# Around the end of a top-k search on Trainium2: casts in its last steps, two banks, split small products, a second buffer for signed scores, and heads normalised on ScalarE

## The chip, the cores and the metric

The kernel runs on all 8 cores of one Trainium2 chip, the same program on each; each core computes 128 of the 1024 output tokens. The metric is the time of the slowest core on the device, in microseconds (us). The engines are PE (TensorE: matmul and transpose; PEld is its weight load), DVE (VectorE), ACT (ScalarE), POOL (GpSimd) and SP (SyncE, which issues the loads). PSUM, which the code calls `ps`, has eight banks (0 to 7).

## The reference, cut to what matters

Two layers run one after the other; the change touches the sparse attention of the first. For each query a score over all earlier positions is formed from 8 small index heads; the 256 best positions are kept, and 8 attention heads use only those.

```python
s = jnp.einsum('bqhd,bkd->bqhk', qib, ki)
score = jnp.einsum('bqhk,bqh->bqk', jax.nn.relu(s), wb)
score = jnp.where(causal, score, -jnp.inf)
_, sel = lax.top_k(score, k_top)                      # k_top = 256
c_sel = jax.vmap(lambda cb, ib: cb[ib])(c, sel)
logits = jnp.einsum('bqhd,bqkd->bqhk', qb, c_sel) * ATTN_SCALE
p = jax.nn.softmax(jnp.where(valid, logits, -jnp.inf), axis=-1)
return jnp.einsum('bqhk,bqkd->bqhd', p, c_sel)
```

Beside it the layer has two other mixers, gates (`sigmoid(g_raw + b_gate)`, 3 x 1024 columns), output projections and a feed-forward part; the second layer has its own mixers. Everything is fp32.

## The kernel before, in words

**Matmuls in three parts.** Each fp32 operand is split in a high part (a cast to a reduced fp32, `fp32r`) and a low part (the rest); a product is three matmuls, high-high, low-high and high-low (`three`, L595). Weights come as panels of 128 x 1024: SP loads them raw, in the order of their use, into 4 slots; ACT casts the high part (`high` and `prepare`, L1018), POOL or DVE subtracts to get the low part (L2051, L1408) into a ring of HOME = 4 slots. A cast therefore waits until PE has used the panel four before. `prepare(p)` casts all panels up to p; `ahead(key, by)` those up to `by` panels past a tile's own. SP's loads go in one order, with the load of `unseen` (a mask, 1 MB) set ahead of panel g2 6, where SP also waits for PE's tile wa 3.

**Tiles.** One tile of dense work (128 columns of a weight for 256 tokens) is one panel, 24 matmuls of 256 columns; its PSUM bank is then drained by ACT (a sigmoid for the gates, L1188) and DVE. The names are g0, g1, g2 (the three gates' columns), wc, wb, wo and so on.

**The search.** The 256th best score of each query is found bit by bit: 31 steps. In each, ACT counts the second query block by a Sign with an accumulator (L1210), DVE the first block by a comparison (L1657), and DVE forms the next candidate (`picked`, `cand`, L1668 and L1670). Before the search the scores are turned in sign in place. Dense tiles (`beside`) are placed in the steps on PE, with their drains.

**Behind the search** (the part that the change touches). Queries come in two blocks: b=0 with 912 keys and b=1 with 1040. DVE runs `choose(0, step)` (L1678 to 1724): sign back, threshold, equal scores, a running count of them, the mask. The 16 pairs of block and head are numbered n = 0 to 15, in four groups g of 4 heads (b = g // 2). For each n: `logits(n)` on PE, mask and row maximum on DVE (`mask`, L1743; for 1040 keys also L1748; L1752), exp with row sum on ACT (`exp`, L1225), reciprocal and normalising on DVE (`probabilities`, L1758, L1760). Then, per chunk r of 128 keys of a group (8, 8, 9 and 9 chunks), PE transposes four heads (`turn`, L786), ACT makes the high part `pt_hi` (`prob_high`, L1233), DVE the low part `pt_lo` (`prob_low`, L1765), and PE multiplies with the keys (`weigh`). `o_hi` and `o_lo` (L1256, L1792) take the group's result.

The last 16 key positions of the second block (`tail`) need 24 small products of 16 columns on PE, whose bank ACT copies to `tail_s` (L1216).

Sixteen dense tiles are kept back as **fillers**, g2 4 to 7, wc 0 to 3 and g1 0 to 7, all in PSUM bank 7, so that each waits for the drain of the one before. Three (FILL_FIRST) run after logits(0), logits(1) and the tail products; logits(2), logits(3) follow, then fillers up to FILL_NEXT = 5, then the groups. In group g, PE's code is turn(g,0), turn(g,1), and for each r: a filler where FILL_AT has one, turn(g, r+2), logits of the next group's head r, weigh(g, r). FILL_AT gives one to r = 0 to 6 of g=0, one to each of g = 1, 2 and 3; the last runs after the attention. In g=0 DVE also runs `choose(1, r)`, r = 0 to 7, one step per chunk.

**What sets the order.** Every engine runs its own instructions in the order in which the code is written, and waits on semaphores; there is no scheduler. So a place in the code is a place in the queue.

Of the kernel before, what the change touches and what calls it, by code (L numbers as in the profile page):

```python
# [101 lines left out]
FILL_BANK = 7  # L102
FILL_FIRST, FILL_NEXT = 3, 5
FILL_AT = [(0, r) for r in range(7)] + [(1, 0), (2, 0), (3, 3)]
# [15 lines left out]
STEP_BANK, TAIL_BANK = 2, 0  # L120
# [98 lines left out]
def build(nc, I, out, rb_scratch):  # L219
    with ExitStack() as ctx:  # L220
# [83 lines left out]
        unseen = place("unseen", [P, sum(KEYS)], F32, XH + 8 * D)  # L304
        tested_2 = place("tested_2", [P, KEYS[1]], F32, KI)
# [131 lines left out]
        logit_full, mask_part, masked, nm_done, exp_done, inv_done, prob_done = (sem(n) for n in ("logit_full", "mask_part", "masked", "nm_done", "exp_done", "inv_done", "prob_done"))  # L437
# [43 lines left out]
        def bank_of(key):  # L481
            return FILL_BANK if key in FILLERS else BANK_OF[key]

# [4 lines left out]
        CH0 = [sum(NCH[:g]) for g in range(5)]  # L488

# [27 lines left out]
        with nc.Block() as block:  # L517
            @block.sync
            def _(sp):
# [48 lines left out]
            def _(pe):  # L568
                def open_tile(key):

                    before = None
                    if key in FILLERS:
                        n = FILLERS.index(key)
                        if n == 0:
                            has_left(LAST_IN[FILL_BANK])
                        before = FILLERS[n - 1] if n else None
# [427 lines left out]
            def _(act):  # L1004
# [201 lines left out]
                for i in range(TOP_BIT + 1):  # L1206
# [3 lines left out]
                    act.activation(part(tested, 1), part(score, 1), ACT.Sign, bias=of(cand, 1), accum_out=of(count, 1)).then_inc(lead_done, 1)  # L1210
                    prepare(min(PANEL_AT["cb", 0] + 1 + PACE * i // 10, PANEL_AT["wa", 3] + 2))
# [3 lines left out]
                act.wait_ge(tail_full, 1)  # L1215
                act.copy(tail_s[:, :, :], ps[:, TAIL_BANK, 0:HEADS * META].rearrange("p (h k) -> p h k", h=HEADS)).then_inc(tail_read, 1)  # L1216

                for key in FILLERS[:FILL_FIRST]:
                    fill(key, HOME - 2)

                def exp(n):
# [4 lines left out]
                                   scale=ATTN_SCALE, accum_out=row_sum[:, g % 2, h:h + 1]).then_inc(exp_done, 1)  # L1226

# [174 lines left out]
            def _(dve):  # L1402
# [243 lines left out]
                for b in range(2):  # L1646
                    dve.tensor_scalar(part(score, b), part(score, b), of(turn_by, b), None, ALU.mult).then_inc(signed, 1)
# [5 lines left out]
                for i in range(TOP_BIT + 1):  # L1653
# [3 lines left out]
                    dve.tensor_scalar(part(tested, 0), part(score, 0), of(cand, 0), of(rank, 0), ALU.is_lt, ALU.add, accum_out=of(count, 0)).then_inc(count_done, 1)  # L1657
# [19 lines left out]
                def choose(b, step, tested, equal, prior):  # L1677
# [4 lines left out]
                    if step == 0 and b:  # L1682
# [6 lines left out]
                        dve.tensor_scalar(tested, x, of(below_cand, 1), of(rank, 1), ALU.is_le, ALU.add, accum_out=of(count, 1)).then_inc(done, 1)  # L1689
# [483 lines left out]
```

## Time and profile before

| | |
|---|---|
| median of 3 runs | 670.82 us (664.51, 670.82, 672.82) |
| the profiled execution | 672.23 us, with a span of 670.0 us on the slowest core (core 1) |
| spans of cores 0 to 7 | 667.0, 670.0, 663.1, 655.7, 662.6, 657.2, 657.1, 660.5 us |
| PE busy | 626.8 us, 94% of the span |
| DVE, ACT, POOL busy | 453.1, 387.3 and 417.5 us |
| chain that ended last | PE 71%, DVE 9%, POOL 6%, DMA 5%, ACT 5% |

A row of a timeline gives start and duration in us, engine, source line, operation, output and input with their buffers' names, partitions and elements; a bracket at its end is the idle time of that engine just before and what ended it. PEclk is TensorE's granted clock as a share of the full one. An engine's next instruction can begin a little before the one ahead of it has ended.

### The profile page before, as it was taken

How to read it: one execution, taken by the hardware profiler on the slowest of the kernel's cores; microseconds unless marked ns; L12 is line 12 of the kernel's file. 1: busy time of each engine (PE TensorE's matmuls, PEld its weight loads, DVE VectorE, ACT ScalarE, POOL GpSimd, SP SyncE). 2: the span in 40 equal slices, each digit the busy share in tenths (PEclk: the TensorE clock that was granted, in tenths of full speed). 3: DMA queues.
4: the chain of work that ended last, by engine and by line, in shares of the span. 5: the costliest groups of instructions: out<-in, count | busy, mean ns of one | idle time of the engine just before them, and what ended most of it. 6: DMA issues, size and time to landing. Idle time of an engine off the chain costs nothing.

```text
span 670.0 us, 12156 instructions; the slowest of 8 cores (655.7 to 670.0 us)
## 1 busy us (share of the span) xinstructions
PE 626.8 (94%) x4632; PEld 591.4 (88%) x4632; DVE 453.1 (68%) x830; ACT 387.3 (58%) x644; POOL 417.5 (62%) x521
## 2 busy tenths in 40 slices
PE   2989999999999899998999999999999999988895
PEld 1889999999999899876899999999999999976683
DVE  3862898889878789877368765765766344436874
ACT  4763776577885546555466563543543654466762
POOL 1345899879994796510494664754655555755684
PEclk9989888888887899998999999999999999999979
DMA  8633344535555353204154458757955566646630
GB/s 262 228 95 95 95 120 133 157 111 177 161 153 170 112 156 96 65 0 126 52 170 161 156 189 261 218 173 167 340 180 142 154 206 189 198 151 222 210 108 32
DMA packets 29009, 103.69 MB, mean 155 GB/s; under 512 B 3332, under 2 KB 3976, under 8 KB 28824
## 3 DMA queue, kind: packets, MB, share of 16 engines
q1 hardware_dynamic: 28056, 99.72, 48.4%
q10 hardware_dynamic: 896, 3.21, 1.5%
q8 instruction: 37, 0.61, 0.4%
q14 instruction: 20, 0.16, 0.1%
HBM read 102.38 MB, written 0.53 MB: 154 GB/s over the span
## 4 chain that ended last, share of the span: by engine, by line
PE 71%; DVE 9%; POOL 6%; DMA 5%; ACT 5%; issue 2%; SPq 1%; POOLq 0%; DVEq 0%; ACTq 0%
PE ps L595 65%; POOL ring_lo L2051 4%; DMA raw<-in_panels 3%; PE ps L657 2%; PE ps L786 2%; ACT ring_hi L1018 2%; DMA raw_more<-in_panels 1%; POOL more_lo L2051 1%; PE ps L715 1%; DVE pt_lo L1765 1%; DMA x_rows<-in_x_rot 1%; DVE logit L1760 1%; DVE logit L1743 1%; DVE x_rows L1459 1%; DVE relu_s L1440 1%
## 5 line engine op out<-in xcount | busy, mean ns | idle before, releaser
L2051 POOL TENSOR_TENSOR ring_lo<-raw,ring_hi 128x256 fp32r<-128x256 f32 (+1 forms) x376 | 310.8, 860 | 166.8 <-ACT ring_hi L1018 166.6
L1018 ACT CAST ring_hi<-raw 128x1024 fp32r<-128x1024 f32 (+1 forms) x127 | 131.0, 1039 | 38.9 <-PE ps L595 30.8
L595 PE MATMUL ps<-xo_hi,ring_hi 128*128 128x256 f32 (+1 forms) x344 | 105.5, 307 | 1.3 <-ACT gate L1188 1.3
L595 PE MATMUL ps<-xo_lo,ring_hi 128*128 128x256 f32 (+1 forms) x344 | 103.9, 302 | 0.0
L595 PE MATMUL ps<-xo_hi,ring_lo 128*128 128x256 f32 (+1 forms) x344 | 103.7, 301 | 0.0
L595 PE MATMUL ps<-hn_hi,ring_hi 128*128 128x256 f32 x352 | 100.4, 285 | 1.2 <-POOL ring_lo L2051 0.9
L595 PE MATMUL ps<-hn_lo,ring_hi 128*128 128x256 f32 x352 | 99.6, 283 | 0.0
L595 PE MATMUL ps<-hn_hi,ring_lo 128*128 128x256 f32 x352 | 99.6, 283 | 0.0
L2051 POOL TENSOR_TENSOR ring_lo<-raw_more,ring_hi 128x256 fp32r<-128x256 f32 (+1 forms) x72 | 57.4, 828 | 43.4 <-ACT ring_hi L1018 43.4
L595 PEld LDWEIGHTS ps<-xo_hi,ring_hi 128*128 128x128 f32 x344 | 73.5, 214 | 4.7 <-issue 4.1
L595 PEld LDWEIGHTS ps<-xo_lo,ring_hi 128*128 128x128 f32 x344 | 73.6, 214 | 0.2
L595 PEld LDWEIGHTS ps<-xo_hi,ring_lo 128*128 128x128 f32 x344 | 73.7, 214 | 0.0
L595 PEld LDWEIGHTS ps<-hn_hi,ring_hi 128*128 128x128 f32 x352 | 67.5, 192 | 2.6 <-POOL ring_lo L2051 1.3
L595 PEld LDWEIGHTS ps<-hn_lo,ring_hi 128*128 128x128 f32 x352 | 67.5, 192 | 0.2 <-issue 0.2
L595 PEld LDWEIGHTS ps<-hn_hi,ring_lo 128*128 128x128 f32 x352 | 67.5, 192 | 0.0
L1408 DVE TENSOR_TENSOR ring_lo<-raw,ring_hi 128x1024 fp32r<-128x1024 f32 (+1 forms) x33 | 43.1, 1307 | 10.0 <-ACT ring_hi L1018 9.8
L595 PE MATMUL ps<-a_hi,ring_hi 128*128 128x256 f32 x176 | 49.8, 283 | 0.0
L595 PE MATMUL ps<-a_lo,ring_hi 128*128 128x256 f32 x176 | 49.8, 283 | 0.0
L595 PE MATMUL ps<-a_hi,ring_lo 128*128 128x256 f32 x176 | 49.8, 283 | 0.0
L1018 ACT CAST ring_hi<-raw_more 128x1024 fp32r<-128x1024 f32 (+1 forms) x33 | 33.3, 1021 | 20.3 <-PE ps L595 14.4
L1210 ACT ACTIVATE tested<-score,cand 128x1040 f32<-128x1040 f32 x31 | 36.1, 1164 | 11.2 <-DVE cand L1670 11.0
L1534 DVE SCALAR_TENSOR_TENSOR score<-relu_s,w_tok,score 128x456 f32<-128x456 f32 (+2 forms) x40 | 35.4, 884 | 6.6 <-ACT relu_s L1139 3.3
(431 smaller groups left out, 1708.1 us busy)
## 6 DMA issues: line engine op xcount, KB each, us to landing
raw<-in_panels SPq DMA_DIRECT2D x137, 512.0 KB, 3.7
raw_more<-in_panels SPq DMA_DIRECT2D x33, 512.0 KB, 4.7
x_rows<-in_x_rot ACTq DMA_DIRECT2D x4, 512.0 KB, 13.8
x_rows<-in_x_rot SPq DMA_DIRECT2D x4, 512.0 KB, 14.1
rows<-in_rows SPq DMA_DIRECT2D x1, 1538.0 KB, 10.0
raw_more<-in_panels SPq DMA_DIRECT2D x4, 384.0 KB, 4.1
raw<-in_panels SPq DMA_DIRECT2D x4, 384.0 KB, 3.7
mem_rows<-in_mem SPq DMA_DIRECT2D x2, 512.0 KB, 4.2
```

The costliest lines, as they stand in the source:

```text
L595: mm = pe.matmul(out_, a[x], b[y], start=first and i == 0, stop=last and i == 2)
L657: mm = pe.transpose(ps[:, 4 + c % 4, o:o + k], row[:, P * c:P * c + P], ident[0:k, 0:k])
L715: mm = pe.matmul(ps[:, 4 + r, 0:w], a[32 * r:32 * r + 32, hg, P * blk:P * blk + P], kk[32 * r:32 * r + 32, k0:k0 + w], start=i == 0, stop= ...
L786: mm = pe.transpose(ps[0:k, n % 2, P * h:P * h + P], logit[:, g % 2, h, P * r:P * r + k], ident[:, :])
L1018: act.copy(w_parts(p)[0], raw_of(p)).then_inc(whi_done, 1)
L1210: act.activation(part(tested, 1), part(score, 1), ACT.Sign, bias=of(cand, 1), accum_out=of(count, 1)).then_inc(lead_done, 1)
L1408: dve.tensor_tensor(lo, raw_of(p), hi, ALU.subtract).then_inc(wlo_dve, 1)
L1440: dve.tensor_tensor_reduce(squares_junk, x_rows[:, r, :], x_rows[:, r, :], 1.0, 0.0, ALU.mult, ALU.add, ss[:, r:r + 1]).then_inc(row_sq_dv ...
L1459: dve.tensor_scalar(own_rows[:, r - 7, :] if r >= 7 else x_rows[0:n, r, :], x_rows[0:n, r, :], rstd[0:n, r:r + 1], None, ALU.mult).then_in ...
L1534: dve.scalar_tensor_tensor(out=score[:, a:a + w], in0=relu_s[:, r, 0:w], scalar=w_tok[:, blk, h:h + 1], in1=score[:, a:a + w], op0=ALU.mul ...
L1743: o = dve.tensor_tensor_reduce(logit[:, g % 2, h, 0:main], flat(logits_bank(n), main), score[:, SC_AT[b]:SC_AT[b] + main], 1.0, SENT, ALU. ...
L2051: o = pool.tensor_tensor(lo[:, wide * j:wide * j + wide], src[:, wide * j:wide * j + wide], hi[:, wide * j:wide * j + wide], ALU.subtract)
```

## The change

- **Casts within the search's last steps.** ACT casts panels g2 6 and g2 7 in steps 28 and 29 of the search (in its 31 steps the highest panel was g2 5's before). On SP the load of `unseen`, with its wait for tile wa 3, goes from ahead of panel g2 6 to ahead of panel wc 0.
- **Two banks.** Fillers 1 and 3 (g2 5 and g2 7) use bank 0, the others bank 7; the tail products go from bank 0 to bank 1. FILL_FIRST is 5 and FILL_NEXT 6: one more filler (wc 1) is ahead of the groups, one fewer in g=0 (r = 0 to 5).
- **Small products between fillers.** The tail products are issued in four pairs of heads, each pair behind one of fillers 1 to 4, instead of all ahead of the first filler. ACT copies `tail_s` after exp(1) instead of ahead of the fillers.
- **Signed scores apart.** The signed scores stand in a buffer of their own, `signed_s`, so that `choose` no longer turns the sign back (in each block a multiplication of 912 or 1040 elements on DVE).
- **ScalarE normalises most heads.** For n = 2 and n from 4 on (13 of 16; `by_act`), ACT multiplies by the reciprocal (`normalised`: Copy with a scale operand) where DVE did; DVE keeps the reciprocal. The transposes wait for ACT's count too. In a chunk the reciprocal is now ahead of `mask` on DVE.

The diff, cut to its core:

```diff
-FILL_BANK = 7
-FILL_FIRST, FILL_NEXT = 3, 5
-FILL_AT = [(0, r) for r in range(7)] + [(1, 0), (2, 0), (3, 3)]
+FILL_BANK, OTHER_BANK, IN_OTHER = 7, 0, (1, 3)
+FILL_FIRST, FILL_NEXT = 5, 6
+FILL_AT = [(0, r) for r in range(6)] + [(1, 0), (2, 0), (3, 3)]
-STEP_BANK, TAIL_BANK = 2, 0
+STEP_BANK, TAIL_BANK = 2, 1
+        signed_s = place("signed_s", [P, sum(KEYS)], F32, XROWS + 24 * D)
+        def by_act(n):
+
+            return n == 2 or n >= 4
-                    if PANELS[p] == ("g2", 6):
+                    if PANELS[p] == ("wc", 0):
                         sp.wait_ge(lin_full, TILE_AT["wa", 3] + 1)
                         sp.dma_start(unseen[:, :], I["unseen"]).then_inc(mask_load, 16)
...
                     if r == 0:
-                        pe.wait_ge(prob_done, 4 * g + 4)
+                        pe.wait_ge(prob_done, 3)
+                        pe.wait_ge(prob_act, 4 * g + 1)
                     if n == 0:
+                        has_left(FILLERS[IN_OTHER[-1]])
+                    if n == 1:
                         pe.wait_ge(tail_read, 1)
...
-                for key in FILLERS[:FILL_FIRST]:
+                for n, key in enumerate(FILLERS[:FILL_FIRST]):
                     filler(key)
+                    if n == 1:
+                        has_left(LAST_IN[TAIL_BANK])
+                    if n:
+                        tail(2 * n - 2)
+                        tail(2 * n - 1)
                 logits(2)
                 logits(3)
...
-                    act.activation(part(tested, 1), part(score, 1), ACT.Sign, bias=of(cand, 1), accum_out=of(count, 1)).then_inc(lead_done, 1)
-                    prepare(min(PANEL_AT["cb", 0] + 1 + PACE * i // 10, PANEL_AT["wa", 3] + 2))
+                    act.activation(part(tested, 1), part(signed_s, 1), ACT.Sign, bias=of(cand, 1), accum_out=of(count, 1)).then_inc(lead_done, 1)
+                    prepare(min(PANEL_AT["cb", 0] + 1 + PACE * i // 10, PANEL_AT["wa", 3] + 2 + min(2, max(0, i + 3 - TOP_BIT))))
...
+                def normalised(n):
+                    g, h = divmod(n, 4)
+                    nk = KEYS[g // 2]
+                    act.wait_ge(inv_done, n + 1)
+                    act.activation(logit[:, g % 2, h, 0:nk], logit[:, g % 2, h, 0:nk], ACT.Copy, scale=inv_sum[:, g % 2, h:h + 1]).then_inc(prob_act, 1)
...
                         if g < 3 and 1 <= r < 5:
                             exp(4 * (g + 1) + r - 1)
+                        if g < 3 and 2 <= r < 6:
+                            normalised(4 * (g + 1) + r - 2)
...
                         dve.tensor_tensor(t, of(cand, b), of(sign, b), ALU.mult).then_inc(done, 1)
-                        dve.tensor_scalar(x, x, of(turn_by, b), None, ALU.mult).then_inc(done, 1)
...
                     dve.reciprocal(inv_sum[:, g % 2, h:h + 1], row_sum[:, g % 2, h:h + 1]).then_inc(inv_done, 1)
+                    if by_act(n):
+                        return
...
-                for h in range(4):
+                mask(0)
+                mask(1)
+                probabilities(0)
+                for key in FILLERS[:FILL_FIRST]:
+                    fill(key)
+                for h in (2, 3):
                     mask(h)
-                    if h:
-                        probabilities(h - 1)
+                    probabilities(h - 1)
                 probabilities(3)
-                for key in FILLERS[:FILL_NEXT]:
+                for key in FILLERS[FILL_FIRST:FILL_NEXT]:
                     fill(key)
```

The order on ACT at the end of the search, before: the Signs (L1210) of the last steps, sigmoids of a dense tile's drain (L1188), the copy of the tail, then the first cast of a panel.

```order
L1210 ACTIVATE tested,count<-score,cand 128x1040
L1188 ACTIVATE gate<-ps,half_bias 128x256
L1210 ACTIVATE tested,count<-score,cand 128x1040 x2
L1216 COPY tail_s<-ps 128x128
L1018 CAST ring_hi<-raw 128x1024
L1188 ACTIVATE gate<-ps,half_bias 128x256
```

The same place on ACT with the change (lines are numbered anew; L1226 is the Sign, L1034 the cast, L1204 the sigmoid).

```order
L1226 ACTIVATE tested,count<-signed_s,cand 128x1040
L1034 CAST ring_hi<-raw 128x1024
L1204 ACTIVATE gate<-ps,half_bias 128x256
L1226 ACTIVATE tested,count<-signed_s,cand 128x1040
L1034 CAST ring_hi<-raw 128x1024
L1226 ACTIVATE tested,count<-signed_s,cand 128x1040
L1204 ACTIVATE gate<-ps,half_bias 128x256
L1034 CAST ring_hi<-raw 128x1024
```

Two casts have moved in between the Signs, and the copy of the tail is gone from here.

The order on DVE in the last two chunks of g=0, before: the low part, the reciprocal and the normalising of the next group's last head, and the last three selections of block 1.

```order
L1765 TENSOR_TENSOR pt_lo<-ps,pt_hi 16x512
L1758 RECIPROCAL inv_sum<-row_sum 128x1
L1760 TENSOR_SCALAR logit<-logit,inv_sum 128x912
L1717 SCALAR_TENSOR_TENSOR equal_112<-prior_113,need,equal_112 128x1040
L1720 SCALAR_TENSOR_TENSOR score<-score,theta,equal_112 128x1040
L1724 SCALAR_TENSOR_TENSOR score<-score,unseen 128x1040
L1792 TENSOR_TENSOR o_lo<-ps,o_hi 128x4x128
```

The same place on DVE with the change.

```order
L1789 TENSOR_TENSOR pt_lo<-ps,pt_hi 16x512
L1780 RECIPROCAL inv_sum<-row_sum 128x1
L1739 SCALAR_TENSOR_TENSOR equal_113<-prior_114,need,equal_113 128x1040
L1742 SCALAR_TENSOR_TENSOR score<-score,theta,equal_113 128x1040
L1746 SCALAR_TENSOR_TENSOR score<-score,unseen 128x1040
L1820 TENSOR_TENSOR o_lo<-ps,o_hi 128x4x128
```

The normalising is gone from DVE here.

The order on ACT in the last chunks of the group g=1, before: exps of the next group's heads between the casts of `pt_hi`.

```order
L1225 ACTIVATE logit,row_sum<-logit,neg_max 128x1040
L1233 CAST pt_hi<-ps 128x512
L1225 ACTIVATE logit,row_sum<-logit,neg_max 128x1040
L1233 CAST pt_hi<-ps 128x512
L1225 ACTIVATE logit,row_sum<-logit,neg_max 128x1040
L1233 CAST pt_hi<-ps 16x512
L1256 CAST o_hi<-ps 128x4x128
```

The same place on ACT with the change (L1238 is the exp, L1245 the new multiplication, L1252 the cast of `pt_hi`).

```order
L1238 ACTIVATE logit,row_sum<-logit,neg_max 128x1040
L1245 ACTIVATE logit<-logit,inv_sum 128x1040
L1252 CAST pt_hi<-ps 128x512
L1238 ACTIVATE logit,row_sum<-logit,neg_max 128x1040
L1245 ACTIVATE logit<-logit,inv_sum 128x1040
L1252 CAST pt_hi<-ps 128x512
L1238 ACTIVATE logit,row_sum<-logit,neg_max 128x1040
L1245 ACTIVATE logit<-logit,inv_sum 128x1040
L1252 CAST pt_hi<-ps 16x512
L1245 ACTIVATE logit<-logit,inv_sum 128x1040
L1279 CAST o_hi<-ps 128x4x128
```

Four multiplications have come in, one behind each of the exps shown and the last behind the last cast.

## Rows read from the trace of the kernel before

**Rows 1.** List of cores: span and mean granted TensorE clock.
```profile
core 1: 670.0 us, clock 0.940
core 2: 663.1 us, clock 0.982
```
**Rows 2.** Busy by stretch: stretch, length, PE, PEld, DVE, ACT, POOL, PEclk, DMA, GB/s.
```profile
219.00:233.00 14.00, 12.94 (x84) 12.31 (x84) 10.58 (x21) 7.21 (x12) 9.46 (x11) 0.81 0.39 115
240.00:265.00 25.00, 25.00 (x182) 23.83 (x182) 23.19 (x42) 12.72 (x20) 18.45 (x25) 1.00 0.48 134
276.00:328.00 52.00, 47.94 (x266) 38.24 (x264) 36.09 (x82) 27.57 (x47) 8.24 (x12) 0.97 0.21 61
328.00:352.00 24.00, 24.00 (x201) 23.83 (x200) 12.28 (x20) 14.23 (x21) 21.63 (x28) 1.00 0.40 133
```
**Rows 3.** Timeline of PE, core 1, from the tail products to turn(0,0).
```profile
210.58 0.18 PE L595 MATMUL ps<-c_hi,q_hi 128*128 128x16 f32 x1
...
213.69 0.40 PE L595 MATMUL ps<-xo_hi,ring_hi 128*128 128x256 f32 x1
...
219.09 0.39 PE L595 MATMUL ps<-xo_hi,ring_hi 128*128 128x256 f32 x1 [0.66 <-ACT gate L1188]
219.31 0.30 PE L595 MATMUL ps<-xo_lo,ring_hi 128*128 128x256 f32 x1
...
221.98 0.30 PE L595 MATMUL ps<-xo_hi,ring_hi 128*128 128x256 f32 x1
...
236.44 1.03 PE L786 MATMUL ps<-ident,logit 128*128 128x128 f32 x8
```
**Rows 4.** Timeline of ACT, core 1, the search's last two Signs.
```profile
208.58 1.17 ACT L1210 ACTIVATE tested<-score,cand 128x1040 f32<-128x1040 f32 x1 [0.28 <-DVE cand L1670]
...
210.48 1.16 ACT L1210 ACTIVATE tested<-score,cand 128x1040 f32<-128x1040 f32 x1 [0.65 <-DVE cand L1670]
```
**Rows 5.** Timeline of DVE, core 1: the sign turned back, and mask(0).
```profile
212.95 0.69 DVE L1699 TENSOR_SCALAR score<-score,turn_by 128x912 f32<-128x912 f32 x1
...
222.71 1.11 DVE L1743 CUSTOM_DVE_ANT_0 logit<-ps,score 128x912 f32<-128x912 f32 x1
```
**Rows 6.** Timelines of PE and DVE, core 1: end of g=0.
```profile
265.27 0.60 PE L786 MATMUL ps<-ident,logit 128*16 128x128 f32 x4
...
267.12 0.14 DVE L1758 RECIPROCAL inv_sum<-row_sum 128x1 f32<-128x1 f32 x1
...
267.93 1.78 DVE L1717 SCALAR_TENSOR_TENSOR equal<-prior,need,equal 128x1040 f32<-128x1040 f32 x1
...
275.13 0.66 PE L786 MATMUL ps<-ident,logit 128*128 128x128 f32 x4 [0.29 <-DVE pt_lo L1765]
```
**Rows 7.** Timelines of ACT and PE, core 1: groups g=1 and g=2.
```profile
281.62 1.17 ACT L1225 ACTIVATE logit<-logit,neg_max 128x1040 f32<-128x1040 f32 x1 [0.15 <-DVE neg_max L1752]
...
288.38 0.56 ACT L1233 CAST pt_hi<-ps 16x512 fp32r<-16x512 f32 x1
...
291.04 1.09 PE L786 MATMUL ps<-ident,logit 128*128 128x128 f32 x8
...
294.82 0.60 PE L786 MATMUL ps<-ident,logit 128*128 128x128 f32 x4
...
312.14 1.09 PE L786 MATMUL ps<-ident,logit 128*128 128x128 f32 x8
```
**Rows 8.** Groups by line and shape, ACT and DVE: count, busy, mean ns, idle before.
```profile
L1018 ACT CAST ring_hi<-raw 128x1024 fp32r<-128x1024 f32 x123 | 127.7, 1046 | 31.6 <-PE ps L595 23.5 <-DMA raw<-in_panels 8.1
...
L1225 ACT ACTIVATE logit<-logit,neg_max 128x1040 f32<-128x1040 f32 x8 | 9.3, 1166 | 2.3 <-DVE neg_max L1752 1.7
...
L1760 DVE TENSOR_SCALAR logit<-logit,inv_sum 128x1040 f32<-128x1040 f32 x8 | 6.1, 762 | 0.3
```
**Rows 9.** Timeline of PE, core 2: matmuls of its first filler.
```profile
207.56 0.28 PE L595 MATMUL ps<-xo_lo,ring_hi 128*128 128x256 f32 x1
...
210.16 0.28 PE L595 MATMUL ps<-xo_hi,ring_lo 128*128 128x256 f32 x1
```

More of the change, by code:

```diff
@@ L481, in bank_of @@
         def bank_of(key):
-            return FILL_BANK if key in FILLERS else BANK_OF[key]
+            if key in FILLERS:
+                return OTHER_BANK if FILLERS.index(key) in IN_OTHER else FILL_BANK
+            return BANK_OF[key]
         def x_group(g):
@@ L573, in open_tile @@
                         n = FILLERS.index(key)
-                        if n == 0:
-                            has_left(LAST_IN[FILL_BANK])
-                        before = FILLERS[n - 1] if n else None
+                        if n < 2:
+                            before = LAST_IN[bank_of(key)]
+                        else:
+                            before = FILLERS[n - 2 if n <= IN_OTHER[-1] + 1 else n - 1]
                     elif key in BANK_BEFORE:
@@ L800, in _, with tail @@
                 logits(1)
-                has_left(LAST_IN[TAIL_BANK])
-                for h in range(HEADS):
+                def tail(h):
                     mm = three(ps[:, TAIL_BANK, META * h:META * h + META], [a[:, h, P:OWN] for a in (q_hi, q_lo)], [a[:, T - META:T] for a in (c_hi, c_lo)], True, True)
-                mm.then_inc(tail_full, 1)
+                    if h == HEADS - 1:
+                        mm.then_inc(tail_full, 1)
                 def filler(key):
@@ L1656, in _ @@
                     dve.wait_ge(cand_done, i + 1)
-                    dve.tensor_scalar(part(tested, 0), part(score, 0), of(cand, 0), of(rank, 0), ALU.is_lt, ALU.add, accum_out=of(count, 0)).then_inc(count_done, 1)
+                    dve.tensor_scalar(part(tested, 0), part(signed_s, 0), of(cand, 0), of(rank, 0), ALU.is_lt, ALU.add, accum_out=of(count, 0)).then_inc(count_done, 1)
                     after = 1 << (bit - 1) if bit else 0
@@ L1688, in choose @@
                         dve.wait_ge(done, 2)
-                        dve.tensor_scalar(tested, x, of(below_cand, 1), of(rank, 1), ALU.is_le, ALU.add, accum_out=of(count, 1)).then_inc(done, 1)
+                        dve.tensor_scalar(tested, part(signed_s, 1), of(below_cand, 1), of(rank, 1), ALU.is_le, ALU.add, accum_out=of(count, 1)).then_inc(done, 1)
                         dve.wait_ge(done, 3)
@@ L1781, in _ @@
                             prob_low(g, r + 2)
+                        if g < 3 and 2 <= r < 6:
+                            probabilities(4 * (g + 1) + r - 2)
                         if g < 3 and r < 4:
                             mask(4 * (g + 1) + r)
-                        if g < 3 and 2 <= r < 6:
-                            probabilities(4 * (g + 1) + r - 2)
                         if g == 0:
```

30 lines of the change are left out of this document (15 added, 15 removed).

## The prediction

> **What bounds the kernel now.** I read the list of cores first. Core 1 is the slowest, 670.0 us, at a mean granted clock of 0.940; core 2 takes 663.1 us at 0.982 [rows 1]. The profiled execution took 672.23 us, 2.2 us more than core 1's span, and lies 1.41 us above the median of 670.82. All sums below are made on core 1 of that execution.
>
> Then I read busy time by stretch, to see where PE is the bound. Around the first attention group (240 to 265 us) and behind the attention (328 to 352) PE is busy without a gap; between 276 and 328 it is busy 47.94 of 52 us, and at the end of the search (219 to 233) 12.94 of 14 [rows 2]. So a shift of the attention's end passes on to the end one for one, and a saving counts only where PE waits: in the 20 us behind the search, and in the groups g=1 and g=2.
>
> Third, the timelines. PE starts the 24 small tail products at 210.58, its first filler at 213.69, and waits 0.66 us for the drain of bank 7 at 219.09; the attention's first transposes, turn(0,0), start at 236.44 [rows 3]. Meanwhile ACT and DVE do the search's last steps [rows 4] and DVE the seven long selections of `choose(0)`, from 212.95 to mask(0) at 222.71 [rows 5]. Within g=0 PE has a filler in each chunk; then a chain on DVE runs from the last transposes at 265.27 to the next group's at 275.13 [rows 6]. In g=1 and g=2, with one filler each, PE is idle for 52.00 - 47.94 = 4.06 us in all [rows 2]; before the first of these groups' transposes it is DVE's `pt_lo` that it waits for [rows 6].
>
> **The change, part by part.**
>
> Casts within the last search steps: each is 1.05 us [rows 8] on ACT, beside idle gaps of 0.28 and 0.65 us before the last two Signs [rows 4]. The first cast delays its Sign by about 0.6, and the Sign at 210.48 then starts at about 211.3. The search ends 0.8 us later. They can be there only because two panel loads on SP now stand ahead of the load of `unseen` and of its wait for tile wa 3; that load goes two panels later, and only the last selection ahead of mask(0), some 10 us on, needs it: no term of its own. What it buys is that the fourth and fifth filler's panels are ready early.
>
> Signed scores apart: DVE's 0.69 us multiplication at 212.95 goes [rows 5], as does one of 1040 elements inside g=0, which lies in PE-bound time and is worth nothing there. -0.6 with its overlap. So mask(0) moves from 222.71 to 222.9.
>
> Two banks, five fillers, split tail: a filler is 24 matmuls. The pitch at core 1's 0.81 clock is (221.98 - 219.31)/20 = 0.134 us, and on core 2, at the full clock, (210.16 - 207.56)/22 = 0.118 [rows 3, 9]. From 210.58 five fillers at 3.2 and four pairs of tail products at 0.8 (a quarter of 213.69 - 210.58) end at 229.8; logits(2) and (3) add 2.8 and wc1 3.2: PE is through at 235.8 with six fillers, where before it did five by 236.44. But the attention does not start when PE is free. logits(2) comes late now, at 231.3; behind it on DVE stand mask(2), 1.1 and its small `neg_max`, then probabilities(1), 0.8, and mask(3), to 234.8 [rows 5, 8]; exp(3) follows on ACT from 234.9 to 236.1 (a cast of 1.05 ahead of it ends by then), and reciprocal and normalising, 0.9. turn(0,0) is at 237.1: **+0.65**. The two-bank saving (the 0.66 wait) turns into PE's idle time before turn(0,0). The new wait for the ACT-made normalisation of head 2 is hidden by head 3's.
>
> g=0: turn(0,0) to 265.27 is PE-bound, 28.8 us, before and after. The filler taken out of its last chunk but one lay beside DVE's chain, so its removal saves nothing. In that chain DVE's normalising between 267.12 and 267.93 [rows 6] goes to ACT, which is idle there: **-0.73**. The same instruction's removal in chunks 2 to 5 lies beside fillers: nothing.
>
> g=1 and g=2: here ACT gets four multiplications of 1040 elements per group, in the very chunks that hold an exp. No row shows such a multiplication on ACT; the nearest is the exp of 1166 ns over the same elements, against DVE's 762 [rows 8]. I take 1.07, an estimate: the exp's time less 0.1 by which the next instruction on ACT may overlap it, and no accumulator to read behind it. From the exp at 281.62 ACT now does three exps (1.17), three multiplications (1.07) and two `pt_hi` casts (0.56 less 0.07 of overlap), 7.7 us, and comes to the last `pt_hi` at 289.3 instead of 288.38, so that turn(2,0) goes from 291.04 to about 291.9 [rows 7]: **+0.9**. In g=2 the last `pt_hi` stands behind the fourth multiplication, 16.7 us after the group's third transposes (294.82); `pt_hi` 0.6, `pt_lo` 0.7 and the last products 0.9 put turn(3,0) at 18.9 instead of 312.14 - 294.82 = 17.3 [rows 7]: **+1.6**. Bounds: if the multiplication were free and DVE's relief counted in full, all of PE's idle time of these two groups would go, -4.06; if it took 1.35, an exp with its accumulator's read (about 0.2) in series, the eight of them would cost 8 x 0.28 = 2.2 more, +4.7. I stay near the middle, since the row closest in kind is the exp.
>
> The Trainium skill, "ScalarE: Activation LUTs", section "Rules for kernel authors", speaks against this part: plain multiplications belong on VectorE. The rows agree, 762 ns against an exp's 1166 over the same tile. The section "What ACT_TABLE_LOAD costs" gives about 280 ns + 0.833 ns per element for an ACTIVATE with one pointer operand, an estimate of 1146 ns here, with which the sum below would stand between its middle and its upper bound; with the multiplications left on VectorE the two terms +0.9 and +1.6 would be nothing and the sum about zero.
>
> **Sum** on core 1: +0.65 - 0.73 + 0.9 + 1.6 = +2.4, 674.6 against 672.23; against the median 673.2. Core 2 ended 6.9 us ahead of core 1 [rows 1]; its terms are the same in kind and at most 2 us apart, so core 1 stays the slowest.
>
> **Rivals.**
>
> Rival B, faster: PE's lead counts and DVE was the limit of the groups. PE is ready 3.7 us earlier with the same fillers (235.8, against five fillers at 236.44 and one of 3.2 after it, 239.5). If mask(2), exp(3) run early enough to use it, and ACT keeps up in g=1 and g=2 so that the -4.06 above is had, it is 672.23 - 3.7 - 4.06 = 664.5, 663.1 against the median. For it: DVE is busy 23.19 of 25 us in g=0, where ACT has 12.72 [rows 2]. Against it: the chain from logits(2) to turn(0,0) has no slack as I lay it out, and ACT's 7.7 us above.
>
> Rival C, slower: the clock. Core 1's granted clock is 0.81 while PE waits little (12.94 of 14 us busy) and is 1.00 from 240 on [rows 2]. The change takes out PE's waits at 219 and before; if the low clock then lasts through g=0, its 28.8 us of PE-bound work at a pitch of 0.134 instead of 0.118 [rows 3, 9] take 13.6% or 3.9 us more: 674.6 + 3.9 = 678.5, 677.1 against the median. From 674.6 to 2% above the median's counterpart are 11 us, so it decides only if the low clock lasts over another 81 us of PE-bound work. Against it: the low clock is over by 240 here [rows 2], in g=0, where PE has no wait.
>
> That nothing changes at all (the terms cancel, 670.8) lies inside the forecast's range.
>
> **How the numbers follow.** The forecast (ACT the limit in g=1 and g=2, +1 to +5) has 0.55; rival B 0.25; rival C 0.15; anything else 0.05. The predicted time is the forecast's, 673.2. The range reaches down to rival B's full gain and up over rival C's first case, and a little past it for the upper bound of the multiplication (+4.7 instead of +2.5): 662.5 to 680. Of a kernel of 671 us 2% is 13.4, about what a measurement can tell from no change; B falls short of it, C passes it only in its far end: faster 0.03, same 0.93, slower 0.04.
>
> **What would show it.** The last two Signs of the search 0.6 and 0.8 us later, with casts ahead of them; mask(0) within 0.5 us of before; turn(0,0) on core 1 near 237.1 with PE idle ahead of it, behind exp(3) and its normalising; the chain between turn(0,7) and turn(1,2) 0.7 shorter; in g=1 and g=2 PE's waits ending on ACT's `pt_hi` instead of DVE's `pt_lo`, with the ACT multiplication at 1.1 us or so. It is wrong if PE passes from wc1 into turn(0,0) without a wait (the lead counts: rival B), if the two groups get shorter, or if the row of granted clocks shows core 1 at 0.81 beyond 240 us.

## The result, and the profile after

The changed kernel took 673.5 us, the median of 20 runs (667.42 to 679.09). The kernel before, run as often beside it, took 667.55 us (664.51 to 672.82), 3.3 us less than the median of three that the forecast stood on. The ratio is 1.0067 with a 95% interval of 1.0044 to 1.0089: slower by 0.4 to 0.9%, some 4.5 us. The ratios here and below are taken over fast runs and need not equal the quotient of two medians (here 1.0089, or 6 us). The loss is clear of the noise, and smaller than the 2% below which the forecast had called a difference the same.

In the profiled execution the slowest core is again one of a pair with a low granted clock, this time cores 2 and 3. The list of cores after, three of its lines:

```profile
core 0: 663.4 us, clock 0.979
core 2: 670.4 us, clock 0.935
core 3: 672.4 us, clock 0.939
```

So core 3 after is read against core 1 before, and the other cores against the others. Busy time by stretch on core 3 after (columns as in [rows 2]):

```profile
219.00:233.00 14.00, 14.00 (x98) 13.74 (x97) 10.15 (x17) 5.80 (x11) 12.75 (x15) 0.81 0.47 131
240.00:265.00 25.00, 25.00 (x183) 23.84 (x182) 17.20 (x36) 15.51 (x24) 14.03 (x20) 1.00 0.35 101
276.00:328.00 52.00, 45.87 (x241) 37.24 (x240) 28.00 (x71) 33.38 (x51) 6.98 (x10) 0.90 0.14 44
328.00:352.00 24.00, 24.00 (x188) 22.68 (x187) 11.81 (x18) 12.14 (x18) 18.25 (x24) 1.00 0.42 127
```

PE's waits of 219 to 233 are gone and DVE has lost 6 us of work between 240 and 265, as meant. But from 276 to 328 PE is idle 6.13 us instead of 4.06, ACT is busy 33.38 us instead of 27.57, and the granted clock of the stretch has gone from 0.97 to 0.90. Where it is low there, core 3 after:

```profile
290.00:294.00 4.00, 3.65 (x23) 3.42 (x22) 1.98 (x3) 3.00 (x5) 0.64 (x1) 0.73 0.00 0
314.00:318.00 4.00, 3.03 (x17) 2.31 (x16) 1.89 (x3) 1.88 (x4) 0.00 (x0) 0.71 0.97 335
318.00:322.00 4.00, 4.00 (x15) 3.30 (x14) 1.39 (x2) 0.95 (x2) 0.00 (x0) 0.50 0.01 3
```

and core 1 before, the stretches that answer to them:

```profile
290.00:294.00 4.00, 3.85 (x29) 3.44 (x30) 2.82 (x6) 2.61 (x4) 0.16 (x1) 1.00 0.00 0
312.00:318.00 6.00, 5.02 (x24) 4.08 (x24) 2.58 (x4) 2.83 (x5) 0.00 (x0) 0.72 0.88 253
318.00:322.00 4.00, 4.00 (x34) 3.87 (x33) 1.38 (x2) 1.54 (x3) 1.85 (x3) 1.00 0.00 0
```

A granted clock of 0.50 is 1.2 GHz, the lower of the two levels. From 318 to 322 PE has no wait after the change and runs at 0.50, where it was at 1.00 before. Two such stretches stand after the change where one stood, and the later one lasts on past 318.

PE's transposes on core 3 after, the first of each step (the rows that answer to [rows 3, 6, 7]), and ACT's copy of the last group's result:

```profile
236.70 0.30 PE L797 MATMUL ps<-ident,logit 128*128 128x128 f32 x1 [1.22 <-DVE logit L1784]
265.27 0.27 PE L797 MATMUL ps<-ident,logit 128*16 128x128 f32 x1
273.91 0.33 PE L797 MATMUL ps<-ident,logit 128*128 128x128 f32 x1 [1.55 <-DVE pt_lo L1789]
289.30 0.50 PE L604 MATMUL ps<-pt_hi,ck_hi 16*128 16x512 f32 x1 [1.70 <-DVE pt_lo L1789]
290.61 0.30 PE L797 MATMUL ps<-ident,logit 128*128 128x128 f32 x1 [0.35 <-issue]
295.87 0.27 PE L797 MATMUL ps<-ident,logit 128*128 128x128 f32 x1
314.56 0.33 PE L797 MATMUL ps<-ident,logit 128*128 128x128 f32 x1
332.07 0.59 ACT L1279 CAST o_hi<-ps 128x512 fp32r<-128x512 f32 x1 [1.77 <-PE ps L604]
```

The same copy on core 1 before:

```profile
328.28 0.59 ACT L1256 CAST o_hi<-ps 128x512 fp32r<-128x512 f32 x1 [1.76 <-PE ps L595]
```

| step (core 1 before, core 3 after) | before, us | after, us | difference | forecast |
|---|---|---|---|---|
| start of turn(0,0) | 236.44 | 236.70 | +0.26 | +0.65 |
| to the last transposes of g=0 | 28.83 | 28.57 | -0.26 | 0 |
| to turn(1,2) | 9.86 | 8.64 | -1.22 | -0.73 |
| to turn(2,0) | 15.91 | 16.70 | +0.79 | +0.9 |
| to turn(2,2) | 3.78 | 5.26 | +1.48 | 0 |
| to turn(3,0) | 17.32 | 18.69 | +1.37 | +1.6 |
| to the copy of the last group | 16.14 | 17.51 | +1.37 | 0 |
| sum to the attention's end | | | +3.79 | +2.4 |

The last two of the rows that the forecast had at nothing, +1.48 and +1.37, are the two stretches at half clock. The spans of the two cores differ by less, 672.4 - 670.0 = 2.4 us: behind this copy core 1 before took another 341.7 us, core 3 after 340.3, and all cores of both kernels between 339.9 and 341.7. So the match of 2.4 us with the forecast is luck.

In the groups the queue of ACT after, core 3, from the second exp of g=1 on:

```profile
280.40 1.17 ACT L1238 ACTIVATE logit<-logit,neg_max 128x1040 f32<-128x1040 f32 x1
281.56 1.15 ACT L1245 ACTIVATE logit<-logit,inv_sum 128x1040 f32<-128x1040 f32 x1
282.62 0.56 ACT L1252 CAST pt_hi<-ps 128x512 fp32r<-128x512 f32 x1
283.08 1.17 ACT L1238 ACTIVATE logit<-logit,neg_max 128x1040 f32<-128x1040 f32 x1
...
286.92 1.15 ACT L1245 ACTIVATE logit<-logit,inv_sum 128x1040 f32<-128x1040 f32 x1
287.97 0.56 ACT L1252 CAST pt_hi<-ps 16x512 fp32r<-16x512 f32 x1
289.34 1.16 ACT L1245 ACTIVATE logit<-logit,inv_sum 128x1040 f32<-128x1040 f32 x1 [0.81 <-DVE inv_sum L1780]
```

ACT has no gap up to the last `pt_hi`. DVE waits for that cast, and PE's wait of 1.70 us at 289.30 hangs behind DVE's `pt_lo`:

```profile
288.56 0.68 DVE L1789 TENSOR_TENSOR pt_lo<-ps,pt_hi 16x512 fp32r<-16x512 f32 x1 [1.91 <-ACT pt_hi L1252]
```

PE waits at turn(2,0) until all four heads are normalised. Its last products end at 290.25 and ACT's fourth multiplication, which had waited for its reciprocal, at 290.50; so the multiplication comes last there, by a little. The groups by shape after give the multiplication's length:

```profile
L1238 ACT ACTIVATE logit<-logit,neg_max 128x1040 f32<-128x1040 f32 x8 | 9.3, 1166 | 0.6 <-DVE neg_max L1774 0.2
L1245 ACT ACTIVATE logit<-logit,inv_sum 128x1040 f32<-128x1040 f32 x8 | 9.2, 1154 | 1.6 <-DVE inv_sum L1780 1.6
```

### The profile page after: what moved, and what is told of

It is laid out like the page before. It is cut to its first block, busy times and chain, and to the rows that moved or that the text cites. A ratio compares the mean times of both kernels' runs of the same rounds, so it can differ in the third digit from the quotient of the medians.

```text
span 672.4 us, 12154 instructions; the slowest of 8 cores (661.5 to 672.4 us)
## 1 busy us (share of the span) xinstructions
PE 626.4 (93%) x4632; PEld 591.6 (88%) x4632; DVE 438.3 (65%) x815; ACT 400.2 (60%) x657; POOL 415.0 (62%) x521
## 4 chain that ended last, share of the span: by engine, by line
PE 73%; DVE 9%; ACT 7%; POOL 5%; issue 3%; DMA 3%; POOLq 0%; DVEq 0%; SPq 0%; ACTq 0%
PE ps L604 67%; POOL ring_lo L2079 3%; DVE score L1557 2%; PE ps L666 2%; PE ps L797 2%; DMA raw_more<-in_panels 1%; POOL more_lo L2079 1%; ACT ring_hi L1034 1%; ACT logit L1238 1%; DMA x_rows<-in_x_rot 1%; PE ps L724 1%; DVE x_rows L1482 1%; ACT pt_hi L1252 1%; DVE pt_lo L1789 1%; DVE relu_s L1463 1%
## 5 line engine op out<-in xcount | busy, mean ns | idle before, releaser
L2079 POOL TENSOR_TENSOR ring_lo<-raw,ring_hi 128x256 fp32r<-128x256 f32 (+1 forms) x376 | 307.4, 851 | 172.4 <-ACT ring_hi L1034 172.3
L1034 ACT CAST ring_hi<-raw 128x1024 fp32r<-128x1024 f32 (+1 forms) x127 | 131.1, 1039 | 40.0 <-PE ps L604 31.3
L1034 ACT CAST ring_hi<-raw_more 128x1024 fp32r<-128x1024 f32 (+1 forms) x33 | 33.4, 1021 | 20.8 <-PE ps L604 14.7
L1789 DVE TENSOR_TENSOR pt_lo<-ps,pt_hi 128x512 fp32r<-128x512 f32 (+1 forms) x34 | 23.0, 687 | 28.6 <-ACT pt_hi L1252 28.6
L1226 ACT ACTIVATE tested<-signed_s,cand 128x1040 f32<-128x1040 f32 x31 | 36.1, 1164 | 9.0 <-DVE cand L1693 8.9
```

Source lines behind the costliest of these rows:

```text
L1034: act.copy(w_parts(p)[0], raw_of(p)).then_inc(whi_done, 1)
L1226: act.activation(part(tested, 1), part(signed_s, 1), ACT.Sign, bias=of(cand, 1), accum_out=of(count, 1)).then_inc(lead_done, 1)
L1789: dve.tensor_tensor(pt_lo[0:k, n % 3, :], ps[0:k, n % 2, :], pt_hi[0:k, n % 3, :], ALU.subtract).then_inc(ptlo_done, 1)
L2079: o = pool.tensor_tensor(lo[:, wide * j:wide * j + wide], src[:, wide * j:wide * j + wide], hi[:, wide * j:wide * j + wide], ALU.subtract)
```

## The experiments

Each ratio is against runs of the kernel before on the same chip (medians of 666.83 to 667.75 us in the three series). Twelve kernels ran; each starts from the changed kernel unless its name begins with "before". The diffs are cut to their main lines: where the split of the heads changes, PE's counts of finished heads and ACT's calls change with it. To compare stages, this table gives the median over the cores with a mean clock above 0.955 in each profiled execution, from the timelines: the last Sign's start, from there to mask(0), to turn(0,0), to the last transposes of g=0, and the times between the groups' result copies.

| kernel | ratio (95%) | last Sign | to mask(0) | to turn(0,0) | g=0 | g=1 | g=2 | g=3 |
|---|---|---|---|---|---|---|---|---|
| before | 1 | 203.2 | 12.2 | 11.2 | 28.8 | 18.0 | 21.1 | 15.4 |
| after | 1.0067 (1.0044 to 1.0089) | 205.5 | 11.8 | 11.7 | 30.1 | 18.5 | 24.3 | 16.1 |
| dve_last_groups | 0.9993 (0.9976 to 1.0009) | 204.1 | 11.8 | 11.7 | 30.1 | 18.1 | 21.9 | 15.5 |
| no_early_casts | 1.0145 (1.0117 to 1.0174) | 203.2 | 12.1 | 18.8 | 29.3 | 18.5 | 24.3 | 16.2 |
| four_fillers_first | 1.0027 (1.0003 to 1.0051) | 204.7 | 11.8 | 9.2 | 29.4 | 19.7 | 24.8 | 17.2 |
| before_act_heads | 1.0157 (1.0137 to 1.0177) | 203.6 | 12.4 | 10.9 | 29.1 | 22.6 | 27.4 | 17.0 |
| before_act_recip_first | 1.0044 (1.0020 to 1.0068) | 203.8 | 12.0 | 11.9 | 28.8 | 19.3 | 24.6 | 17.1 |
| combo_vector | 1.0006 (0.9985 to 1.0027) | 204.7 | 11.8 | 14.2 | 28.8 | 18.1 | 22.0 | 14.7 |
| combo_shared | 0.9999 (0.9972 to 1.0025) | 204.7 | 11.8 | 14.2 | 28.8 | 17.3 | 20.4 | 14.7 |
| shared_alone | 1.0003 (0.9971 to 1.0035) | 204.9 | 11.8 | 11.8 | 30.2 | 17.3 | 21.2 | 16.2 |
| shared_four_first | 0.9953 (0.9917 to 0.9989) | 205.1 | 11.8 | 9.2 | 30.1 | 18.0 | 20.4 | 14.7 |
| one_bank | 1.0083 (1.0040 to 1.0126) | 204.4 | 11.8 | 12.6 | 29.4 | 18.5 | 24.3 | 16.8 |
| tail_together | 1.0221 (1.0168 to 1.0273) | 203.9 | 10.2 | 21.9 | 30.1 | 18.5 | 24.3 | 16.7 |
| tail_in_one_piece | 1.0112 (1.0052 to 1.0173) | 204.3 | 11.8 | 13.2 | 30.0 | 18.7 | 25.0 | 17.0 |

No run takes out the separate signed scores alone; what they are worth is read from the traces only.

**Which part costs the time.** Heads 8 to 15 back on VectorE:

```diff
-            return n == 2 or n >= 4
+            return n == 2 or 4 <= n < 8
```

> The changed kernel, but the multiplications of heads 8 to 15 (made within the groups g=1 and g=2) go back to VectorE; heads 2 and 4 to 7 stay on ScalarE. Theory A (ScalarE's multiplications are the limit of g=1 and g=2, and the longer PE waits there bring stretches of half clock into g=2 and g=3): the group g=1, from one group's result copy to the next, goes from 18.5 back to 18.0 us, g=2 from 22.9 to 24.3 back to 21.1, and the half-speed stretches near 284 and 308 to 320 us shrink to one of 3.4 us; 4 to 5 us off, about 669 (ratio to the kernel before about 1.000). Theory B (the fillers put ahead of logits(2), and so the late first transposes, cost the time): no change, 673 (1.007). Theory C (the casts in the last search steps): no change, 673.

666.08 us, 0.9993: the whole loss is gone, some 5 us by the ratios, as expected. g=1 is back at 18.1 us and g=2 at 21.9; cores without a half-clock stretch in g=2 have 21.2. Theory A stands: this part carries the loss. PE now waits for VectorE again, core 0 of that kernel:

```profile
278.74 0.51 PE L604 MATMUL ps<-pt_hi,ck_hi 128*128 128x512 f32 x1 [0.67 <-DVE pt_lo L1790]
280.61 0.49 PE L604 MATMUL ps<-pt_hi,ck_hi 16*128 16x512 f32 x1 [0.90 <-DVE pt_lo L1790]
```

Then the same part alone, on the kernel before:

```diff
+        def by_act(n):
+
+            return n >= 4
...
+                        if g < 3 and 2 <= r < 6:
+                            normalised(4 * (g + 1) + r - 2)
```

> The kernel before with one part of the change alone: heads 4 to 15 are multiplied by their reciprocal on ScalarE, in the same places of its queue as in the change. Theory A: g=0's end 0.7 to 1.2 us shorter, g=1 0.5, g=2 1.8 to 3.2 and g=3 up to 1.4 us longer: 2 to 4 us slower than the kernel before, 670 to 671 (1.003 to 1.006). Theories B and C: only the 0.7 to 1.2 us off, 666.5 (0.998).

677.09 us, 1.0157, some 10 us slower where 2 to 4 were expected: g=1 takes 22.6 us and g=2 27.4. On ACT, core 4:

```profile
285.09 1.16 ACT L1238 ACTIVATE logit<-logit,inv_sum 128x1040 f32<-128x1040 f32 x1 [1.28 <-DVE inv_sum L1772]
286.16 0.57 ACT L1245 CAST pt_hi<-ps 128x512 fp32r<-128x512 f32 x1
```

ACT waits 1.28 us for a reciprocal that stands on VectorE behind the next head's mask, and the cast of `pt_hi` waits behind it. The next kernel puts the reciprocal ahead of the mask, as the change does:

```diff
+                        if g < 3 and 2 <= r < 6:
+                            probabilities(4 * (g + 1) + r - 2)
                         if g < 3 and r < 4:
                             mask(4 * (g + 1) + r)
-                        if g < 3 and 2 <= r < 6:
-                            probabilities(4 * (g + 1) + r - 2)
```

> As before_act_heads (the kernel before with heads 4 to 15 multiplied on ScalarE), and VectorE's reciprocal ahead of the mask of the same chunk, as in the change. Theory A1 (with the mask ahead, ScalarE waits in its queue for the reciprocal, and the cast of pt_hi behind it with it, so that the order on VectorE made before_act_heads as slow as it was): the group g=1 goes from 22.6 to about 18.5 us, g=2 from 27.5 to 23 or 24, and the time from 677 to 669 to 671 (1.003 to 1.006). Theory A2 (the multiplication's own length on ScalarE is what costs, wherever the reciprocal stands): at most 2 us less, 675.

670.62 us, 1.0044: g=1 falls to 19.3 and g=2 to 24.6 us. Theory A1 holds, though both stay 0.6 to 0.8 us above its figures. That small reordering, which the forecast passed over, is worth over 1% where ScalarE normalises.

**Shared between the two engines.** One edit of the changed kernel:

```diff
-            return n == 2 or n >= 4
+            return n == 2 or 4 <= n < 10 or n in (12, 13)
```

> The changed kernel with one edit: heads 10, 11, 14 and 15 back on VectorE, so that each engine has two of the four multiplications in g=1 and in g=2. Theory A (an engine with all four is the limit): g=1 17.3 us instead of 18.5 and g=2 20.4 instead of 22.9 to 24.3, 6 us under the change and 1 to 2 under dve_last_groups: 664 to 665 (0.996). Rival (any of them on ScalarE costs what four cost, since the last pt_hi waits for the last of them): 669 to 671.

667.18 us, 1.0003. The stages came out as theory A had them (g=1 17.3 us, shorter than with all four on either engine; g=2 21.2, and 20.4 on the cores without half clock), and the time fell by 0.6% against the change. The 664 to 665 us expected weren't reached, and it isn't below dve_last_groups (0.9993): the stretch at half clock behind turn(0,0) and one at the end of g=2 remained in most cores.

The Trainium skill, "ScalarE: Activation LUTs", section "Rules for kernel authors", puts plain multiplications on VectorE. For all four of a group the runs agree (18.1 and 21.9 us against 18.5 and 24.3); for two of four the measurement goes the other way, since both engines are in the chain there. The estimate of 1146 ns, from the Trainium skill, "ScalarE: Activation LUTs", section "What ACT_TABLE_LOAD costs", is close to the measured 1154. Both are durations: less the overlap of 0.1 us that the forecast takes off, the estimate comes to 1.05, next to the forecast's 1.07 and not above it, as the forecast has it.

**What the early casts buy.**

```diff
-                    prepare(min(PANEL_AT["cb", 0] + 1 + PACE * i // 10, PANEL_AT["wa", 3] + 2 + min(2, max(0, i + 3 - TOP_BIT))))
+                    prepare(min(PANEL_AT["cb", 0] + 1 + PACE * i // 10, PANEL_AT["wa", 3] + 2))
```

> The changed kernel without the two casts in search steps 28 and 29 (ScalarE casts g2 6 and g2 7 behind the search again). Theory A: within 1 us of the changed kernel, 673, since the search's last Sign was late by 0.4 us only on the core of low clock that ends last. Theory C: the last Sign 0.4 to 2.7 us earlier, as the cores differ, and as much off the time: 670 to 671 (1.004). Theory B: as A, or 1 us slower, since the third and fourth filler's panels are ready later.

675.97 us, 1.0145: theory B had the cause, the later panels, but 1 us for it; A and C expected no loss. The last Sign is earlier, by 0.7 to 2.3 us against the kernels with the casts (by medians; the cores of one kernel spread by 1 to 6 us there). But turn(0,0) comes 18.8 us behind mask(0) instead of 11.7. PE's fillers wait for their panels, core 0:

```profile
208.79 0.38 PE L604 MATMUL ps<-xo_hi,ring_hi 128*128 128x256 f32 x1 [1.13 <-POOL ring_lo L2079]
215.88 0.58 PE L604 MATMUL ps<-xo_hi,ring_hi 128*128 128x256 f32 x1 [3.45 <-POOL ring_lo L2079]
```

With five fillers ahead of logits(2), the casts are what makes the change's order possible: net of what they cost at the search, some 5 us are saved, by the ratios.

**Where the fillers stand.**

```diff
-FILL_FIRST, FILL_NEXT = 5, 6
-FILL_AT = [(0, r) for r in range(6)] + [(1, 0), (2, 0), (3, 3)]
+FILL_FIRST, FILL_NEXT = 4, 5
+FILL_AT = [(0, r) for r in range(7)] + [(1, 0), (2, 0), (3, 3)]
```

> The changed kernel with four fillers ahead of logits(2) and one behind logits(3) (five in all ahead of the groups, seven in g=0 again); the small products of the tail go three, three and two heads behind fillers 1 to 3. Theory B: logits(2) is 3.6 us earlier on PE and turn(0,0) about 3 us earlier (233.5 instead of 236.7 on a core of low clock, 225.3 instead of 228.3 on one of full clock), its wait of 1.2 to 3.3 us and the half-speed stretch behind it shrink, and the kernel gets 3 to 4 us shorter, 670 (1.002). Theory A: the same gain ahead of g=0, but the loss of g=1 to g=3 stays, so it can't get below 669. Were the seventh filler of g=0 free as the forecast had it, all of the earlier start is kept.

668.38 us, 1.0027. turn(0,0) is 2.5 us earlier behind mask(0), where about 3 were expected. But not all is kept: g=1 is 1.2 us longer. turn(1,2) on core 1 stands at 264.11, 2.74 us behind the copy of g=0's result (261.37); in the change on core 3 it is 273.91, and 1.96 us. The seventh filler of g=0 takes PE's time just where the group's chain ends.

Both edits together, with six fillers ahead of the groups (combo_vector), and the same with shared heads (combo_shared):

> The changed kernel with heads 8 to 15 back on VectorE, and with logits(2) and (3) behind the fourth filler, two fillers behind them (six ahead of the groups, as in the change). Theories A and B together: g=1 and g=2 as in dve_last_groups (18.1 and 21.2 to 23.8), turn(0,0) 9.5 us behind mask(0) instead of 11.7, or when PE has done its six fillers, without a long wait and so without a half-speed stretch in g=0: 2 to 3 us under dve_last_groups, 663 to 664 (0.995). If the early start is lost again at the end of g=0: 666 (0.999).

> As combo_vector, but of the four heads per group the first two (8, 9, 12 and 13) are multiplied on ScalarE, the last two on VectorE. Theory A (each of the two engines is the limit of g=1 and g=2 when it has all four): g=1 about 17.0 us and g=2 about 20, 1 us less each, with fewer stretches of half clock: 660 to 662 (0.991). Rival (any multiplication on ScalarE holds up the pt_hi casts): g=1 18.1 or longer, 664 or more.

667.75 us, 1.0006, and 667.08 us, 0.9999: both short of what was expected. g=1 and g=2 were as forecast (17.3 and 20.4 with shared heads), but turn(0,0) was late, for a cause that the edit itself brought. The two fillers behind logits(3) have the same bank, core 0 of combo_vector:

```profile
229.89 0.55 PE L604 MATMUL ps<-cy_hi,ring_hi 128*128 128x256 f32 x1 [2.98 <-DVE gated L1635]
```

VectorE drains the first only after all four heads' masks. With one filler there, and shared heads:

> The changed kernel with heads 8, 9, 12 and 13 on ScalarE and 10, 11, 14 and 15 on VectorE, four fillers ahead of logits(2), one behind logits(3) and seven in g=0. In combo_shared the second filler behind logits(3) waited 2.98 us for VectorE's drain of the first in the same bank; here it is gone. Theories A and B: turn(0,0) 9.5 us behind mask(0), instead of 12.8 to 15 in combo_shared and 11.7 in the change; g=1 17.3 to 18, g=2 20.4; 662 (0.992). If the seventh filler of g=0 costs 0.8 us of g=1 and the wait ahead of turn(0,0) a half-speed stretch, 664 (0.995).

664.45 us, 0.9953 (0.9917 to 0.9989), the fastest version tried and the one that beats both kernels, if by little; the expectation's lower end, 662, wasn't reached. On core 4, a core without any half clock, from the copy of g=0's result to those of g=1 and g=2:

```profile
261.30:279.40 18.10, 17.32 (x98) 13.87 (x98) 14.08 (x35) 13.10 (x22) 5.45 (x8) 1.00 0.18 58
279.40:299.80 20.40, 19.46 (x112) 15.58 (x112) 14.67 (x36) 13.60 (x23) 2.83 (x4) 1.00 0.12 40
```

PE is idle 0.78 and 0.94 us, and that core's span is 654.4 us. A wait of 2.4 us ahead of turn(0,0) remains.

**Two banks, and the split of the small products.** All fillers in bank 7 again:

```diff
-                return OTHER_BANK if FILLERS.index(key) in IN_OTHER else FILL_BANK
+                return FILL_BANK
```

> The changed kernel with all fillers in bank 7 again, so that each waits for the one before to be drained. The forecast's step: the second bank's saving is 0.66 us per filler on PE, and what PE gains ahead of logits(2) is kept only as far as logits(2) is what mask(2) waits for. Theory F1: logits(2) up to 2.6 us later (four waits of 0.66), turn(0,0) as much later, 675 to 676 (1.011). Theory F2 (PE's wait of 2.3 us ahead of turn(0,0) hides it): 673 (1.007).

672.99 us, 1.0083 (1.0040 to 1.0126): not told apart from the change. Of the four waits of 0.66 us only one is there, at the second filler:

```profile
205.94 0.36 PE L601 MATMUL ps<-xo_hi,ring_hi 128*128 128x256 f32 x1 [0.66 <-ACT gate L1201]
```

Between the later fillers the pairs of small products cover the drain, so the second bank has nothing left to hide.

For the split there were two tries. In the first, all small products stood ahead of the fillers:

> The changed kernel with the 24 small products of the tail together ahead of the first filler again. Theory D (the split takes away a stretch of half clock behind the small products, which stands in every core of the kernel before): a stretch of half clock of 3.4 us behind the tail, PE through with its six fillers 1.7 us later; since PE waits 1.2 to 3.3 us ahead of turn(0,0), a part of that is hidden, though logits(2) is late too: 1 to 2 us slower than the changed kernel, 675. The forecast had the split as worth nothing of itself: 673.5.

680.28 us, 1.0221, but the test measured something else. PE waits for bank 1, whose last tile of the search VectorE drains late, core 0:

```profile
206.49 0.38 PE L604 MATMUL ps<-c_hi,q_hi 128*128 128x16 f32 x1 [5.43 <-DVE mix L1619]
```

In the second they stand in one piece behind the second filler, where the bank is free:

```diff
-                    if n:
-                        tail(2 * n - 2)
-                        tail(2 * n - 1)
+                        for h in range(HEADS):
+                            tail(h)
```

> The changed kernel with the 24 small products in one piece behind the second filler (tail_together had them ahead of the first, where PE waited 5.4 us for bank 1, so that it showed the bank's wait and not the split). Theory D (small products in one piece bring a stretch of half clock of 3.4 us behind them; the pairs don't): half clock behind the second filler, logits(2) 1.5 us later and turn(0,0) too, 674 to 675 (1.009). Theory D0 (no such stretch, or hidden): 673 (1.007).

674.83 us, 1.0112 (1.0052 to 1.0173). On six of eight cores a stretch at 0.50 stands behind the small products, as here on core 4, while PE has no wait:

```profile
208.00:210.00 2.00, 2.00 (x20) 2.00 (x20) 2.00 (x3) 1.36 (x2) 2.00 (x2) 1.00 0.80 195
210.00:214.00 4.00, 4.00 (x26) 4.00 (x26) 3.90 (x4) 0.00 (x0) 4.00 (x3) 0.68 0.12 43
214.00:216.00 2.00, 2.00 (x16) 2.00 (x15) 1.87 (x2) 1.04 (x2) 2.00 (x2) 0.78 0.77 244
```

No core of the changed kernel has one there, and in the kernel before every core has one behind its small products, at once or some us later. On core 1 before it stands in the first filler:

```profile
211.00:214.00 3.00, 3.00 (x24) 3.00 (x24) 2.84 (x10) 0.87 (x3) 0.00 (x0) 0.81 1.01 399
215.00:218.00 3.00, 3.00 (x16) 3.00 (x16) 2.96 (x3) 0.08 (x1) 2.84 (x2) 0.50 1.02 277
```

So the split takes this stretch away, a gain on PE that the forecast doesn't name. With the split taken back, turn(0,0) is 1.5 us later, as theory D has it; on the total the interval overlaps with the change's.

## Why the prediction was right, and where it was off

The forecast was +2.4 us and a time of 673.2 us; measured were 673.5 us and, by the ratio, about +4.5 us. The direction and the reason (ScalarE becomes the limit of g=1 and g=2) held; that the absolute time agrees so closely is luck: the median of three that it stood on was 3.3 us too high, and the step itself was about twice the forecast's.

- *Search end, +0.8.* The last Sign starts 0.4 us later on the pair of low clock; kernels with the casts have medians of 203.9 to 205.5 us on the other cores, those without 203.2 to 203.8. The sign is right; the size isn't settled by this, as the cores of one kernel spread by more.
- *mask(0) at 222.9.* It came at 222.15: the multiplication saved was worth a little more and the casts cost less.
- *turn(0,0) at 237.1, behind head 3's normalising.* 236.70, after a wait of 1.22 us for just that instruction. Right. On the cores at full clock the wait was 2.3 to 3.3 us.
- *Two banks: their saving turns into idle time.* Right in the result (one_bank), for a simpler reason: the small products between the fillers cover the drains.
- *The filler taken from g=0 saves nothing.* Wrong by about 0.8 us: four_fillers_first, which has it back, starts turn(1,2) that much later behind the copy. Before, PE waited only 0.29 us ahead of turn(1,2) [rows 6], so with that filler in place a shorter chain on VectorE could give little more. The step had looked at VectorE's chain and not at PE's own work.
- *End of g=0, -0.73.* It was -1.22. Besides the normalising, `equal` took 1.27 us instead of 1.78; what had slowed it was not tried.
- *g=1 +0.9, g=2 +1.6.* +0.79 and +1.37, in the order of work that was forecast: the last `pt_hi` behind multiplications. The 1.07 us taken for a multiplication in ACT's queue was 1.06 (281.56 to 282.62 above), and from the second exp to the last `pt_hi` of g=1 ACT took 7.6 us (280.40 to 287.97) where 7.7 were forecast. The sign that was named, PE's waits ending on `pt_hi`, isn't in the rows: they still end on `pt_lo`, and it is DVE that waits for `pt_hi`.
- *The clock.* This is the term that was missing. Rival C spoke of the 0.81 lasting longer; it ended as before, by 238 us at the latest (the stretch from 234 to 238 has 0.98). What grew was the half clock behind PE's longer waits: +1.48 us behind turn(2,0) and +1.37 us in g=3 on core 3, more than the two terms forecast for g=1 and g=2 came to (+2.16). In g=0 it cost 1.3 us on four of the six cores at full clock, where turn(0,0) had waited 2.29 to 3.26 us; core 6 lost 2.5 us. The forecast had kept such stretches out of its sum, though on core 1 the profile before had one behind the small products and one in g=3.
- *Rival B.* The forecast's reason against it, that the chain from logits(2) has no slack, held for five fillers. With four, 2.5 us of it are to be had, and g=1 and g=2 gain when each engine takes half of the multiplications. Rival B's gain was 7.7 us; shared_four_first has about 3 of them (0.9953), the change none. (Its 239.5 is 239.6 by its own terms, which changes nothing.)

## What to carry to other kernels

When a step moves to an engine with idle time, read that engine's queue in the stage where the step falls, not its busy share: ACT was busy 27.57 of 52 us around g=1 and g=2 before, and set their end once it had the multiplications; of the splits tried, the best gave each of two engines half of the steps. A small instruction that another engine waits for (the reciprocal) belongs ahead of a long one that it doesn't need. And a wait on PE costs its length and, where the granted clock falls behind it, part of what follows, so that shortening waits can pay more than their sum.

## What was not expected of the hardware

- Behind waits of 1 to 3 us, PE was granted 0.50 (1.2 GHz) for some us, then 1.00 again. It doesn't follow every wait: cores 0 and 1 of dve_last_groups waited 2.29 and 2.85 us ahead of turn(0,0) and had none in g=0, while cores 2 to 7 with 2.82 to 3.25 us had one.
- The half clock also followed a dense run of small products without any wait just ahead (tail_in_one_piece: PE busy 4.00 of 4 us at 0.68, and 26 matmuls where 34 fit at the pitch of [rows 9]). Two of its eight cores had none.
- A multiplication by a per-partition operand takes ACT 1154 ns over 1040 elements, as long as an exp (1166), where VectorE takes 762. In the queue it takes 1.06 us, as the next instruction begins before it ends.
